# Smaller first transfers, later token turns, an unsplit value pair and six tail buffers loaded during the heads

**Profiler page.** The page is one execution under the profiler, slowest core; times in us unless marked ns, Lnnn a source line. Parts: engine busy times, 40 slices in busy tenths (PEclk is TensorE's granted clock), DMA queues, the critical chain, the costliest instruction groups (busy, mean ns, idle before and its releaser), DMA issues.

```text
span 743.1 us, 12161 instructions; the slowest of 8 cores (732.0 to 743.1 us)
## 1 busy us (share of the span) xinstructions
PE 699.0 (94%) x5049; PEld 647.5 (87%) x5049; DVE 345.8 (47%) x746; ACT 206.9 (28%) x447; POOL 182.6 (25%) x117
## 2 busy tenths in 40 slices
PE   5978998999999979999999999999997999999996
PEld 4868897999979968898889888899997979999985
DVE  1867242234637215545546454452220232667675
ACT  5566102342231003222132121322101123434343
POOL 2360430433600150070061041000100002444452
PEclk9989899999999999999999999999998999999999
DMA  8979689803607661020111102006899968898970
GB/s 251 324 204 231 180 220 281 240 1 82 175 18 224 185 198 57 1 114 1 58 69 46 57 1 114 30 13 204 256 318 324 324 230 276 269 320 286 319 236 29
DMA packets 43542, 125.65 MB, mean 169 GB/s; under 512 B 3936, under 2 KB 15072, under 8 KB 42976
## 3 DMA queue, kind: packets, MB, share of 16 engines
q1 hardware_dynamic: 34592, 117.54, 51.3%
q10 hardware_dynamic: 8896, 7.34, 3.5%
HBM read 118.05 MB, written 6.82 MB: 168 GB/s over the span
## 4 chain that ended last, share of the span: by engine, by line
PE 76%; DMA 11%; ACT 4%; DVE 3%; issue 2%; SPq 2%; POOL 1%; DVEq 0%; POOLq 0%; ACTq 0%
PE ps L1220 13%; PE ps L809 7%; PE ps L892 5%; PE ps L893 5%; PE ps L894 5%; PE ps L791 4%; PE ps L793 4%; PE ps L792 4%; DMA tail_raw<-w_stream 4%; DMA x_by_token<-attn 4%; PE ps L965 3%; PE ps L1031 3%; PE ps L823 2%; PE ps L1069 2%; PE ps L952 2%
## 5 line engine op out<-in xcount | busy, mean ns | idle before, releaser
L1220 PEld LDWEIGHTS ps<-xg,tail_raw 128*128 128x128 f32 x832 | 96.3, 190 | 1.4
L1220 PE MATMUL ps<-xg,tail_raw 128*128 128x130 f32 x832 | 97.2, 275 | 0.0
L672 POOL TENSOR_SCALAR w_hi<-raw 128x1024 fp32r<-128x1024 f32 x24 | 29.3, 1222 | 227.2 <-PE ps L894 123.1
L892 PE MATMUL ps<-w_hi,h_hi 128*128 128x256 f32 x256 | 73.4, 287 | 4.2 <-POOL w_lo L674 4.2
L893 PE MATMUL ps<-w_lo,h_hi 128*128 128x256 f32 x256 | 73.2, 286 | 0.0
L894 PE MATMUL ps<-w_hi,h_lo 128*128 128x256 f32 x256 | 73.1, 286 | 0.0
L809 PE MATMUL ps<-h_own,raw 128*128 128x130 f32 x576 | 68.2, 275 | 1.3 <-DVE qp_lo L1480 1.0
L809 PEld LDWEIGHTS ps<-h_own,raw 128*128 128x128 f32 x576 | 66.6, 190 | 2.6 <-issue 2.1
L674 POOL TENSOR_TENSOR w_lo<-raw,w_hi 128x1024 fp32r<-128x1024 f32 x26 | 64.8, 2494 | 11.5 <-ACT w_hi L1861 9.5
L762 POOL TENSOR_TENSOR d_lo<-tail_raw,d_hi 128x1024 fp32r<-128x1024 f32 x22 | 52.9, 2404 | 52.5 <-ACT d_hi L2168 52.5
L1806 DVE TENSOR_TENSOR mm<-cv,ab 128x128 f32<-128x128 f32 x22 | 48.5, 2203 | 29.5 <-ACT cv L2161 29.5
(11 more groups left out here) (296 smaller groups left out, 1465.5 us busy)
## 6 DMA issues: line engine op xcount, KB each, us to landing
tail_raw<-w_stream SPq DMA_DIRECT2D x102, 512.0 KB, 7.6
raw<-w_stream SPq DMA_DIRECT2D x84, 512.0 KB, 6.4
x_by_token<-attn ACTq DMA_DIRECT2D x8, 512.0 KB, 8.4
wk<-w_stream SPq DMA_DIRECT2D x8, 512.0 KB, 10.9
raw<-x_by_token SPq DMA_DIRECT2D x8, 512.0 KB, 5.2
attn<-x SPq DMA_DIRECT2D x6, 512.0 KB, 9.9
attn<-mem SPq DMA_DIRECT2D x2, 512.0 KB, 7.0
x_more<-x SPq DMA_DIRECT2D x2, 512.0 KB, 15.0
```

The lines of the kernel that those rows point to most:

```text
L892: pe.matmul(out_ap, hi[:, k, tokens], w_hi[:, place, k, :], start=(k == 0), stop=False)
L1220: last = pe.matmul(ps[:, pair_bank(key), j * Q:(j + 1) * Q], raw_tile(n)[:, k, :], source[:, k, :], start=(k == 0), stop=(k == NK - 1))
```

**Starting point.**

- time, median of 3 (lowest to highest): 746.59 us (745.74 to 755.67)
- profiled execution, its own time: 744.94 us
- its span on the slowest core, core 7 (all cores 732.0 to 743.1): 743.1 us
- TensorE matmul busy: 699.0 us, 94%
- TensorE weight load busy: 647.5 us, 87%
- VectorE / ScalarE / GpSimd busy: 47% / 28% / 25%
- DMA: 125.65 MB, mean 169 GB/s

**Computes.**

```python
def reference(x, mem, ...):                     # x 1x1024x1024, mem 1x256x1024, float32
    proj = rmsnorm(x, mix_norm_g) @ w_in        # differential q/k/v, dilated q/k/v, gates
    o_diff = diff_attention(...)                # 8 heads, two softmax maps each
    o_dil = dilated_mixer(...)                  # 3 groups x 4 heads, 129 strided keys per query
    y = g_diff * (o_diff @ w_branch_diff) + g_dil * (o_dil @ w_branch_dil)
    x = x + y @ w_out
    mk, mv = split(rmsnorm(mem, mem_norm_g) @ w_ckv)    # memory keys and values
    x = x + cross_attention(rmsnorm(x, cross_norm_g) @ w_cq, mk, mv) @ w_co
    a, b = split(rmsnorm(x, ffn_norm_g) @ w_up)
    x = x + (gelu(causal_dwconv(a) + conv_b) * b) @ w_down
    return rmsnorm(x, final_norm_g)
```

**Modification.**

- Memory rows arrive in three transfers (two tiles, two tiles, four tiles) where there were two of four, and the first three weight tiles in two halves each; the first halves of the three key projections are computed before any second half. Only the columns needed first are loaded first.
- x turn k follows memory tile k + 2 (before: k + 1), and the order of the loads of x and of weights is another.
- The first pair of value tiles is multiplied in float32, unsplit; GpSimd's two early splits go, ScalarE and VectorE begin the splits.
- The ring of tail buffers has 16 places (before: 14). Six of them are loaded while the heads run, ahead of the others, which wait for the last head as before; some views of the heads are moved to leave those six free.

```diff
-TAIL_RAW = 14
+TAIL_RAW = 16
+TAIL_FREE = (4, 5, 7, 9, 14, 15)
+TAIL_SLOTS = TAIL_FREE + tuple(i for i in range(TAIL_RAW) if i not in TAIL_FREE)
...
-        return n >= W_MEM + NK
+        return n >= W_MEM + NK + 2
...
-X_AFTER = 1
+X_AFTER = 2
+HALVED = 3
...
-BY_POOL, BY_DVE, BY_ACT = 2, NK, NK + 2
+BY_DVE, BY_ACT = NK - 2, NK
...
-            return raw[:, RING_AT["w", n] % RAW] if n < W_TAIL else tail_raw[:, (n - W_TAIL) % TAIL_RAW]
+            return raw[:, RING_AT["w", n] % RAW] if n < W_TAIL else tail_raw[:, TAIL_SLOTS[(n - W_TAIL) % TAIL_RAW]]
...
             def load(n):
-                if n < W_TAIL + TAIL_RAW:
+                if n < W_TAIL + len(TAIL_FREE):
+
+                    sp.wait_ge(tb_full, TURN["do", DIL_H - 1] + 1)
+                    sp.wait_ge(diff_table, 2)
+                elif n < W_TAIL + TAIL_RAW:
 
                     sp.wait_ge(tb_full, TURN["o", DIFF_H - 1] + 1)
...
             def load_mem(i):
-                k = slice(i * NK // 2, (i + 1) * NK // 2)
+                k = (slice(0, 2), slice(2, 4), slice(4, NK))[i]
                 sp.dma_start(mem_x[:, k, :], mem[k].rearrange("k p m -> p k m")).then_inc(mem_in[i], 16)
 
-            sp.dma_start(col[:, :], columns).then_inc(const_in, 16)
+            def first_half(n):
+
+                sp.dma_start(raw[:, n, 0:NK // 2], w_stream[n][:, 0:NK // 2]).then_inc(w_first[n], 16)
+
+            def second_half(n):
+                sp.dma_start(raw[:, n, NK // 2:NK], w_stream[n][:, NK // 2:NK]).then_inc(w_in[n], 16)
+
+            sp.dma_start(col[:, 0:C_GATE], columns[:, 0:C_GATE]).then_inc(const_in, 16)
             load_mem(0)
-            fill_ring(0)
+            first_half(0)
             load_mem(1)
-            fill_ring(1)
+            first_half(1)
+            first_half(2)
+            load_mem(2)
+            for n in range(HALVED):
+                second_half(n)
             sp.dma_start(idn[:, :], ident).then_inc(idn_in, 16)
             load_x(0)
-            fill_ring(2)
+            fill_ring(3)
             load_x(1)
+            fill_ring(4)
+            load_x(2)
+            fill_ring(5)
+            load_x(3)
+            sp.dma_start(col[:, C_GATE:], columns[:, C_GATE:]).then_inc(cols_in, 16)
             sp.dma_start(lam_rows.rearrange("p i e -> p (i e)"), lambdas).then_inc(lam_in, 16)
-            fill_ring(3)
-            load_x(2)
-            load_x(3)
-            fill_ring(4)
+            fill_ring(6)
             load_x(4)
-            for k in range(len(x_slot), NK):
-                fill_ring(k)
-                load_x(k)
+            fill_ring(7)
+            load_x(5)
+            fill_ring(8)
+            fill_ring(9)
+            load_x(6)
+            fill_ring(10)
+            load_x(7)
...
             for i in range(to_own + DIL_H - 1, len(RING)):
                 fill_ring(i)
-            for n in range(W_TAIL, W_TAIL + TAIL_RAW):
+                ahead = i - RING_AT["w", W_DIFF + 12]
+                if 0 <= ahead < len(TAIL_FREE):
+                    load(W_TAIL + ahead)
+            for n in range(W_TAIL + len(TAIL_FREE), W_TAIL + TAIL_RAW):
                 load(n)
...
             def mem_values(v, j):
                 key = ("mv", v, j)
+                if v == 0:
+                    wait_bank(key)
+                    for i in range(2):
+                        n = W_MEM + NK + i
+                        if j == 0:
+                            pe.wait_ge(*loaded(n))
+                        for k in range(NK):
+                            last = pe.matmul(pj(key, 2 * P)[:, i * P:(i + 1) * P], mn_f[:, k, j * P:(j + 1) * P], raw_tile(n)[:, k, :],
+                                             start=(k == 0 and i == 0), stop=(k == NK - 1), skip_group_check=True)
+                    last.then_inc(pj_ready, 1)
+                    return
...
-            under = {2: mem_sums, 3: mem_rows_spread, 11: x_sums, 13: x_rows_spread}
+            under = {2: mem_sums, 4: mem_rows_spread, 13: x_sums, 15: x_rows_spread}
+            for n in range(HALVED):
+                mem_keys(n, slice(0, NK // 2))
             for n in range(2 * NK):
                 if n < NK:
-                    mem_keys(n)
+                    mem_keys(n, slice(NK // 2 if n < HALVED else 0, NK))
...
             for k in range(NK):
-                square_x(k)
                 if k >= 2:
                     store_x(k - 2)
-                split_x(k)
                 if k >= 1:
                     take_x(k - 1)
-            for i in (2, 3):
-                round_weights(i)
+                square_x(k)
+                split_x(k)
+                if k == NK - 2:
+                    for i in range(2):
+                        round_weights(i)
             store_x(NK - 2)
+            round_weights(2)
             take_x(NK - 1)
+            round_weights(3)
+            store_x(NK - 1)
...
```

More of the change, by code:

```diff
@@ L116, in is_split, with place_of @@
     return n < W_GATE and (n - W_DIFF) % 6 not in (1, 5)
-SPLIT_TILES = ([n for n in range(W_MEM + NK, W_DIL)] + [dil_tile("k", 0, h) for h in range(DIL_H)] + [dil_tile("v", 0, h) for h in range(DIL_H)]
+SPLIT_TILES = ([n for n in range(W_MEM + NK + 2, W_DIL)] + [dil_tile("k", 0, h) for h in range(DIL_H)] + [dil_tile("v", 0, h) for h in range(DIL_H)]
                + [n for n in range(W_DIFF, W_GATE) if is_split(n)])
 SPLIT_NO = {n: i for i, n in enumerate(SPLIT_TILES)}
+def place_of(i):
+    return (i + SPLIT // 2) % SPLIT
 def ring_order():
@@ L132, in ring_order @@
     order += [("x", b) for b in range(NB)]
-    order.append(("w", W_DIFF + 1))
+    order += [("w", W_DIFF + i) for i in (1, 2, 3)]
     for h in range(DIL_H):
         order += [("w", dil_tile("v", g, h)) for g in (1, 2)]
-    return order + [("w", n) for n in range(W_DIFF + 2, W_TAIL)]
+    return order + [("w", n) for n in range(W_DIFF + 4, W_TAIL)]
 RING = ring_order()
@@ L358, in trunk_layer @@
         _, wk = phase(("gap7", [P, ATTN + RAW * D]), ("wk", [P, 2, DIL_H, NK, P]))
-        df_raw, df_raw_h, df_bias, df_bias_h = (view(at, S) for at in (6256, 7280, 8304, 6256))
+        df_raw, df_raw_h, df_bias, df_bias_h = (view(at, S) for at in (6 * S, 7 * S, 8 * S, 6 * S))
         df_p = [view(at, S) for at in (2048, 3072)]
-        df_a, df_ph = view(10352, S), view(11376, S)
+        df_a, df_ph = view(10 * S, S), view(11 * S, S)
         df_v = view(0, 2 * S).rearrange("p (b e) -> p b e", e=2 * P)
         AT = OWN + 2 * HALO
-        df_aT = view(12400, NB * (OWN + TURN_BLOCK)).rearrange("p (b q) -> p b q", q=OWN + TURN_BLOCK)
+        df_aT = view(12 * S, NB * (OWN + TURN_BLOCK)).rearrange("p (b q) -> p b q", q=OWN + TURN_BLOCK)
         _, mn_hi, mn_lo = phase(("gap0", [P, 10 * S]), ("mn_hi", [P, NK, MEM], F32R), ("mn_lo", [P, NK, MEM], F32R))
@@ L383, in trunk_layer @@
         o_flat = o_all[:, :, :].rearrange("p a b -> p (a b)")
-        _, mn_f = phase(("gap9", [P, ATTN + RAW * D + 2 * SPLIT * D + NK * S - NK * MEM]), ("mn_f", [P, NK, MEM]))
+        _, mn_f = phase(("gap9", [P, ATTN + RAW * D]), ("mn_f", [P, NK, MEM]))
         _, mem_sqs = phase(("gap8", [P, ATTN + RAW * D + 2 * SPLIT * D + 2 * NK * S - NK * MEM]), ("mem_sqs", [P, NK, MEM]))
@@ L404, in trunk_layer @@
         xh_mx, xh_nm, xh_den, xh_rd = (x_st[0:8, 12 + i:13 + i] for i in range(4))
-        const_in, idn_in, const_ok, warm = sem("const_in"), sem("idn_in"), sem("const_ok"), sem("warm")
+        const_in, cols_in, idn_in, const_ok, warm = sem("const_in"), sem("cols_in"), sem("idn_in"), sem("const_ok"), sem("warm")
         w_in = [sem(f"w_in{i}") for i in range(RAW)]
@@ L420, in trunk_layer @@
         tb_full, tb_free = sem("tb_full"), sem("tb_free")
-        mem_sq, mem_sum, mem_ss, mem_ms, mem_root, mem_spread = (
-            sem("mem_" + n) for n in ("sq", "sum", "ss", "ms", "root", "spread"))
-        mem_in = [sem(f"mem_in{i}") for i in range(2)]
+        mem_sq, mem_sum, mem_ss, mem_stat, mem_spread = (
+            sem("mem_" + n) for n in ("sq", "sum", "ss", "stat", "spread"))
+        mem_in = [sem(f"mem_in{i}") for i in range(3)]
+        w_first = [sem(f"w_first{i}") for i in range(HALVED)]
         mem_rows, mem_scaled, mem_hi, mem_lo = sem("mem_rows"), sem("mem_scaled"), sem("mem_hi"), sem("mem_lo")
@@ L446, in trunk_layer @@
         d_rounded, d_ready, down_done = sem("d_rounded"), sem("d_ready"), sem("down_done")
-        gain_in, fin_sq, fin_ms, fin_root, fin_done, fin_out = (
-            sem(n) for n in ("gain_in", "fin_sq", "fin_ms", "fin_root", "fin_done", "fin_out"))
+        gain_in, fin_sq, fin_stat, fin_done, fin_out = (
+            sem(n) for n in ("gain_in", "fin_sq", "fin_stat", "fin_done", "fin_out"))
         TABLES = 2 + 4 + 2 + 5
@@ L502, in by_act @@
         def by_act(i):
-            return BY_POOL <= i < BY_ACT
+            return i < BY_ACT
         def rounded(i):
             if by_act(i):
-                return w_rounded_act, i - BY_POOL + 1
+                return w_rounded_act, i + 1
```

(128 more changed lines are left out.)

**After the run.** Faster: a run takes 0.57% less time than it did.

Eight runs of each kernel gave a median of 741.84 us against 746.16 us before; the ratio is 0.9943 (95% interval 0.9915 to 0.997). In the profiles the slowest core went from 743.1 to 739.0 us, the mean of the eight spans from 738.2 to 736.0. The forecast was 734. In some executions two or more cores run at a lower granted clock (0.95 where the others have 0.98 to 0.99); the ratios leave out those that this made clearly slower, and in the profiles of the last two experiments, where cores 4 to 7 ran so, only cores 0 to 3 are compared.

The account below looks back on a forecast made before the run. TensorE is busy 94% of the span, so gains come only from its waits or low clock: memory stage about 7 us plus tail 7, 14 of 746.6, some given back: 734 us. Over 2% faster 0.36, within 2% 0.61, slower 0.03.

Parts of the forecast that it names:

- the tail: Tail: the late first tile beyond the 14 buffers and the slow clock behind it both go, 7 us.
- the memory stage: Memory stage: earlier start, half of the 6.26 us wait and the unsplit value pair, net about 7 us.
- a 4.38 us wait in the output projection: Tail: first tile beyond the 14 buffers comes 4.38 us late; six tiles loaded in the heads should remove this.
- 2.7 us of low clock: Tail, behind the late tile: clock at 0.55 of full speed costs 2.7 us more, which should go.
- the forecast's own terms: Memory stage: earlier start, later turns easing the store wait, and unsplit value pair; net about 7 us.
- an earlier start: Memory stage: with half tiles in front TensorE starts near 5 us instead of 8.03, 3 us earlier.
- an unsplit pair: Second value pair's 3.32 us wait and slow clock: saves 2 to 3 us, costs about 1.5 in float32 products.
- ScalarE's wait for the store of a turned tile: Memory stage: ScalarE's copy waited 12.06 us for an earlier tile's store, as stores share saturated DMA engines with loads.
- one key tile of delay: Turning one tile later gives stores 3.62 us more; same bytes, so only half of TensorE's 6.26 us counted.
- The strongest way to the other side: Later stores collide with value and dilated-key weights: memory stage 10 us longer, tail's gain lost, 750 us; no separate chance.

Follow-up runs that it names:

- the last two experiments: Changed kernel with the sums back at steps 11 and 13, plus whole first transfers (0.9834 of before) or stores cut to one eighth (no time given).

**Why the prediction was wrong.**

The forecast saw two parts in the change, one in the tail and one in the memory stage, and gave each 7 us of gain. The kernel became 0.6% faster, 4.3 us by the medians, where 12 to 13 were forecast.

**Right, and undersized: the tail.** The forecast was that six tail tiles loaded in the heads remove a 4.38 us wait in the output projection and 2.7 us of low clock behind it. The stretch from the branch projections to the cross attention became 5.9 us shorter in the mean of the cores, and on one core the granted clock over the output projection rose from 0.95 to 1.00. With all 16 buffers loaded behind the heads a wait of 4.3 us came back. What the forecast did not have: the two added buffers shorten the down products by 4.9 us. They are as short (94.7 us) with 16 buffers and no early load. Before, ScalarE had stood 20.6 us for down weights on one core, and TensorE's share of that, 3.1 us, was booked as waits for VectorE, so that it did not look like a transfer. With the tail's part alone the kernel took 0.9864 of the time before: some 10 us, more than the 7 forecast.

**Wrong: the memory stage, forecast 7 us shorter, measured 9.5 us longer.** This is the step that failed, and it misses by 16.5 us. The main cause, 8.7 of them, is a reordering in the diff that the forecast did not price: the sums of x's squares and the spread of their roots move from steps 11 and 13 of the stage to 13 and 15, the last. With nothing but that undone, the first dilated key projection began at 91.6 us instead of 100.3. Two things are lost by the move. The spread begins a chain through three engines: ScalarE's copy, then in ScalarE's order the rounding of the first dilated key weights, then GpSimd's remainder. That chain had run under the last value pair; now TensorE stands 5.08 us for it. And the sums had filled the gap in which the third pair's weights are still being split; now TensorE stands 4.21 us there on the same core. Behind the wait the granted clock is low as well: on that core it is 0.60 from 102 to 107 us, with TensorE busy throughout, and 1.00 from 107 to 112, where before the same products began at 1.00; that is part of the 1.3 us that the dilated stage got longer. The later turns of x have a share too: with them alone undone, and the sums still late, that projection began at 96.4 us. The two shares do not add up, and the two were not undone together.

The other 7.8 us are the forecast's own terms, which came to nothing: with the sums alone put back the projection began at 91.6 us, and before the change at 90.8. The kernel would then have come near the forecast all the same (mean span of the cores 726.0 us, 736.0 with the whole change, 738.2 before), but by luck: the tail gives more than its 7 us, and the memory stage none. The next two paragraphs take these terms.

**Wrong: an earlier start and an unsplit pair shorten the stage.** The forecast put the start near 5 us, 3 us earlier; it came at 7.6 in the mean, 1.5 earlier. And it was worth nothing: the second value pair began at 63.3 us in the mean of the eight cores, where it had begun at 63.4. With whole transfers again (and the sums in their old place) TensorE started 2.1 us later than with halves, and the stage ended 2.8 us earlier. The unsplit first pair was to save 2 to 3 us of wait and slow clock before the second pair, and as the second pair began no earlier, nothing of that is seen; this part was not undone alone.

**Right about the store, wrong about what eases it.** The forecast named ScalarE's wait for the store of a turned tile, 12.06 us on the slowest core, and took one key tile of delay, 3.62 us, as half a remedy for the wait of TensorE behind it. The wait for the store became longer, from 9.0 to 12.1 us in the mean of the eight cores, and TensorE's waits for turned tiles to be copied stayed, 5.4 and 5.3 us. On one core the store is issued at 22.0 us and lands 19.6 us later. From there ScalarE works through x, on that core with one more wait of 3.49 us for a store, and only then, at 61.0 us, rounds the value weights for the second pair. The halved first transfers have a part in the longer wait: with whole ones (and the sums in their old place) it was 7.0 us on four cores where it was 12.9 with halves; by what way, stays open. With the stores cut to one eighth of their bytes (and the sums in their old place) the stage ended 11.4 us earlier than with whole stores.

**Not in the forecast: the heads, 2.0 us shorter.** The diff also loads two value tiles of the first head pair ahead of the far dilated values. On one core a wait of 4.0 us for GpSimd's remainder went, and one of 1.6 us for a weight tile came. The tail's part alone leaves the heads at 324.4 us, so it is the other part that shortens them (322.3); that it is this order of loads was read from the waits, not tried alone.

The strongest way to the other side was told as a collision of later stores with loads that lengthens the memory stage by 10 us. The size was right, the mechanism not: the copy that waits for the first store did come 4 us later in the mean of the cores, but the second value pair began as before, and what lengthened the stage was the place of the sums behind it. And the tail's gain was not lost with it.

**What to carry to other kernels.**

A diff that is told as smaller transfers can hold a reordering that costs more than the transfers save: price every line that moves a producer, above all one whose consumers sit behind other work in an in-order engine. Put a reduction whose result must cross several engines as early as its inputs allow, since it also fills the gaps of what comes next. Before starting an engine earlier, find the wait that ends last in its stage: here it was a store, and the start had no part in it. Read such a wait on all cores before pricing its cure: the 12.06 us were the longest of eight, and the mean was 9.0. Before crediting a prefetch to one wait, look for the same transfer behind waits booked to compute engines later on.

**What the runs showed of the hardware.**

A store of 512 KB took 19.57 us from its issue at 22.0 us while loads were running; the shortest of the eight stores of that core landed in 3.9 us. The DMA queues in the stretch from 22 to 41.6 us, core 2, after (q1: SyncE's loads; q10: ScalarE's stores; packets, MB, share of the 16 engines):

```profile
q1 hardware_dynamic: 1711, 5.43, 90.0%
q10 hardware_dynamic: 1149, 0.58, 9.8%
```

The loads moved about 3.2 KB in a packet, the stores about 0.5 KB. So the stores had two packets for three of the loads', but a tenth of the bytes and of the engines' time. The Trainium skill, DMA: Bandwidth & Descriptors, section Queues, rings and completion order, says that each DMA engine takes turns between the queues that have work, one whole packet at a time, and that such a packet is a bundle of typically 9 to 17 descriptors. The rows here do not test that: no run shows whether what the profile counts as a packet is such a bundle, none changed the packet size, and the counts vary (1812 of the stores to 1287 of the loads on the same core before, from 24 to 42.5 us). What the runs do show is that a store of the same 512 KB took from 3.9 to 19.57 us on one core, and that ScalarE's wait for the first of them was 12.9 us with halved first loads beside it and 7.0 us with whole ones. In this stage a store in small pieces shared the engines with loads in large ones, and ScalarE waited for it 12.1 us in the mean of the eight cores; that the size of the pieces is the reason is not shown.
